# Two experts of 64 tokens in one gathered slot, and new places for the second layer's stages

## The chip, the cores and the metric

The kernel runs on one core of one Trainium2 chip. A core has TensorE (PE, matrix products into PSUM; "PEld" is its weight load), VectorE (DVE), ScalarE (ACT), GpSimd (POOL, which here issues the gathers) and SyncE (SP, which issues plain loads), and 16 DMA engines that move data between HBM and the on-chip SBUF. The metric is the device time of one execution in microseconds (us).

## The reference

Two transformer blocks on 512 tokens of width 1024, all in fp32. Block one mixes by a state-space model and sliding-window attention; block two by compressed, selected and windowed attention and a short convolution, with a modulation from a vector `c`. Each block ends in a product-key retrieval of experts ("PEER"), and that part moves nearly all the bytes:

```python
q = (xn @ w_q).reshape(B, S, PEER_HEADS, 2, PEER_QDIM // 2)
s = jnp.einsum('bshpd,hpkd->bshpk', q, sub_keys)
v_half, i_half = lax.top_k(s, PEER_TOPK)                 # top 16 of 128, twice a head
cand = v_half[..., 0, :, None] + v_half[..., 1, None, :]
top_s, top_c = lax.top_k(cand.reshape(B, S, PEER_HEADS, PEER_TOPK * PEER_TOPK), PEER_TOPK)
experts = i1 * PEER_NKEYS + i2                           # 8 heads x 16 = 128 experts a token
g = jax.nn.softmax(top_s.astype(jnp.float32), axis=-1)
...
u = expert_u[ec]                                         # 1024 numbers an expert
act = jax.nn.gelu(jnp.einsum('cd,ced->ce', xc, u).astype(jnp.float32))
return jnp.einsum('ce,ced->cd', gc * act, expert_v[ec])
```

512 tokens x 128 experts x 2 layers x 8 KB (a U row and a V row) are 1.07 GB of gathered rows.

## The kernel before, in words

The 512 tokens are 4 tiles of 128. Tiles 0 to 3 are layer 1, tiles 4 to 7 the same tokens in layer 2. The gathered part runs as one long row of 1024 **slots**, 128 a tile (`NSLOT`). A slot is one indirect DMA of 128 rows of 8 KB (U beside V) into a ring of 5 U and 10 V places, then:

- POOL issues the gather of slot s when the dot of slot s-5 has freed the U place and the V sum of slot s-10 the V place;
- DVE computes the **dot** of 128 U rows with the normalised tokens (line 396), one number a row;
- ACT applies gelu to two slots' numbers and scales an identity by them and by the gate (`weigh`, `gated`): `diag`;
- PE adds the weighted V rows into two PSUM banks (`vmm`, line 1596): the **V sum**. In the kernel before, row p of a slot belongs to token p, and four 64x64 products a slot are made, one in each quarter of the array:

```python
for c in range(2):
    for half in range(2):
        q = (half + c) % 2
        r = t.matmul(PA[half][64 * q:64 * q + 64, :], diag[64 * half:64 * half + 64, s % (2 * PAIR), :],
                     v_row(s)[64 * half:64 * half + 64, 512 * q:512 * q + 512], start=(k == 0),
                     stop=(k == 127), tile_position=(64 * half, 64 * q))
```

Between the slots, on the same engines, runs everything else: for each tile of layer 1 the **stages** norm, win (input projection), qk, mid (attention and state space), branch, route (query projection and scores) and top; for layer 2 the stages are done for a **pair** of tiles at once (pair 4 is tiles 4 and 5, pair 6 tiles 6 and 7): norm, win (24 blocks of weights), conv, cmp, att, wout, route. `top_part` finds the 16 best of one head of one tile in five parts (q = 0 to 3 on DVE, then `gates`), which write the indices `idx` and the gates `gate` of 16 slots.

Each engine runs its own program in order. What order that is, tables of slot numbers decide: `place(n, part, f)` gives the slot at which a stage (or a fraction f of it) of tile or pair n stands, and `pace` first issues the slots' work (`slots`) up to that number, then the stage's. `tops` and `exps` say behind which slot each part of a top-16 stands. So a stage is given a number of slots; if its work takes longer than the gathers of these slots, the slots wait, and the DMA engines run dry once the 5 slots of lead are used up. If it takes less, it is covered.

Weights come in blocks of 0.5 MB through 6 places (`wsl`), issued by SP in the order in which PE uses them. `Lane.wait_ge` puts a wait for a named mark into the engine's program.

In the kernel before, pair 4's stages start at slot 372, with the lengths of `L2_PARTS`, and pair 6's at slot 540, with the lengths times 1.85:

| | norm | win | conv | cmp | att | wout | route | end |
|---|---|---|---|---|---|---|---|---|
| pair 4, before | 372 | 378 | 408 | 414 | 432 | 460 | 469 | 480 |
| pair 4, changed | 360 | 367 | 395 | 403 | 424 | 459 | 475 | 491 |
| pair 6, before | 540 | 551 | 607 | 618 | 651 | 703 | 719 | 740 |
| pair 6, changed | 524 | 532 | 564 | 573 | 603 | 690 | 716 | 744 |

A pair needs what the tiles before it have left (pair 6 the sums of tiles 2 and 3, which end at slot 511), and must have its first indices by the slots that use them (512 and 768).

## Time and profile before

| | |
|---|---|
| runs before | 3383.36 us median of 3 (3370.70 to 3387.14) |
| profiled execution | 3388.79 us, of which the span from first to last instruction 3387.1 us |
| busy share of the span | PE 73%, DVE 69%, ACT 38%, POOL 33% |
| DMA | 1295.01 MB, mean 382 GB/s |

The profile is of one execution. Its time stands 5.4 us above the median of the runs. The view of stretches (windows) cuts the span at given times and shows for each stretch the busy time of each engine with the number of its instructions, TensorE's granted clock as a share of full speed, the busy share of the DMA engines and the rate. The cuts used here are the starts of the dots of the slots in the table above, found by counting the dots: pair 4's stages stand from 1490 to 1875 us, pair 6's from 2030 to 2650 us.

### The profile page before, as it was taken

The page shows a single profiled execution, that of the slowest core. Times are in us where ns is not written, and L with a number is a line of the kernel's source. Part 1 is how long each engine was busy: PE and PEld are TensorE (multiplying, and loading weights), DVE is VectorE, ACT ScalarE, POOL GpSimd, SP SyncE. Part 2 cuts the span into 40 slices and gives each one's busy share as a digit, 9 for nine tenths or more (in the row PEclk, how much of TensorE's full clock was granted, in tenths as well). Part 3 has the DMA queues.
Part 4 walks back from the last instruction along what each step waited for, and adds up shares of the span by engine and source line. Part 5 has one row for each costly group of instructions (what it writes and reads, how often), then busy time and mean ns, then how long its engine had stood idle before and what let it go on. Part 6 is the DMA issues. An engine that isn't in the chain of part 4 may idle for free.

```text
span 3387.1 us, 40572 instructions
## 1 busy us (share of the span) xinstructions
PE 2476.8 (73%) x14052; PEld 1057.2 (31%) x14052; DVE 2324.1 (69%) x5515; ACT 1299.8 (38%) x3580; POOL 1130.9 (33%) x1038
## 2 busy tenths in 40 slices
PE   8787778787787867969778658867888655555554
PEld 3443233223332233326444214532334211111111
DVE  6418784687947888375884676578985677677754
ACT  1113542444424444242582344235762333333322
POOL 0002342323433244242332343334333344444442
PEclk9698879888898988979888878987879877777777
DMA  7689999999999999999997999999989899999997
GB/s 226 192 307 407 417 382 409 404 395 416 411 402 418 416 406 410 403 401 385 409 358 297 367 419 414 418 382 419 340 321 356 352 416 418 418 412 412 419 414 325
DMA packets 214057, 1295.01 MB, mean 382 GB/s; under 512 B 26934, under 2 KB 30294, under 8 KB 82776
## 3 DMA queue, kind: packets, MB, share of 16 engines
q0 software_dynamic: 148320, 1076.50, 78.8%
q1 hardware_dynamic: 64860, 213.81, 16.9%
q8 instruction: 110, 1.80, 0.2%
q10 hardware_dynamic: 672, 2.12, 0.2%
q14 instruction: 95, 0.78, 0.1%
HBM read 1289.62 MB, written 2.71 MB: 382 GB/s over the span
## 4 chain that ended last, share of the span: by engine, by line
PE 33%; DMA 28%; DVE 19%; issue 10%; POOL 4%; ACT 3%; POOLq 0%; ACTq 0%; SPq 0%; DVEq 0%
DMA ring<-in_k_uv,idx 12%; PE ps L1596 10%; PE ps L1673 9%; DMA ring<-in_k_vu,idx 9%; DVE ring L396 8%; DMA wsl<-in_k_wu 7%; PE ps L1929 5%; POOL ring L2230 4%; PE ps L1939 2%; DVE big L449 2%; PE ps L1650 1%; PE ps L1820 1%; DVE pers L449 1%; ACT L1179 1%; PE ps L1766 1%
## 5 line engine op out<-in xcount | busy, mean ns | idle before, releaser
L1596 PE MATMUL ps<-ring,diag 64*64 64x512 f32 x8192 | 1266.1, 745 | 530.3 <-ACT diag L1179 511.1
L396 DVE CUSTOM_DVE_ANT_0 ring<-ring,xn 128x1024 f32<-128x1024 f32 x1024 | 1239.1, 1221 | 480.6 <-DMA ring<-in_k_vu,idx 247.4
L2230 POOL DMA_INDIRECT ring<-in_k_vu,idx x514 | 572.0, 1113 | 1200.1 <-DVE aw L396 710.2
L2230 POOL DMA_INDIRECT ring<-in_k_uv,idx x510 | 552.8, 1084 | 955.9 <-DVE aw L396 662.4
L1596 PEld LDWEIGHTS ps<-ring,diag 64*64 64x64 f32 x8192 | 314.8, 159 | 1316.4 <-ACT diag L1179 799.4
L1179 ACT ACTIVATE aw<-aw 128x2 f32<-128x2 f32 x512 | 103.9, 203 | 1158.0 <-DVE aw L396 1156.0
L1673 PE MATMUL ps<-wsl,xT 128*128 128x512 f32 x896 | 432.7, 627 | 41.7 <-DMA wsl<-in_k_wu 32.5
L1179 ACT ACT_TABLE_LOAD x316 | 405.4, 1283 | 11.4 <-DVE fin L423 5.2
L1179 ACT ACTIVATE diag<-gid,aw 128x64 f32<-128x64 f32 x1024 | 308.7, 341 | 219.5 <-PE ps L1596 203.1
L1179 ACT ACTIVATE gid<-ident,gate 128x64 f32<-128x64 f32 x1024 | 292.5, 332 | 0.0
L1673 PEld LDWEIGHTS ps<-wsl,xT 128*128 128x128 f32 x896 | 167.3, 197 | 304.2 <-issue 235.0
L1929 PE MATMUL ps<-pers,wsl 128*128 128x256 f32 x896 | 210.2, 395 | 16.5 <-DVE pers L454 8.9
L1929 PEld LDWEIGHTS ps<-pers,wsl 128*128 128x128 f32 x896 | 174.7, 198 | 65.6 <-issue 40.5
L1179 ACT ACTIVATE big<-ps 128x512 f32<-128x512 f32 (+4 forms) x58 | 30.5, 540 | 207.4 <-PE ps L1673 115.6
L1820 PE MATMUL ps<-pers,rowB 128*128 128x64 f32 x224 | 51.5, 423 | 74.1 <-DVE rowB L695 49.7
L396 DVE DVE_READ_ACCUMULATOR2_ANT aw<- 128x1 f32 x1024 | 84.8, 83 | 0.0
L1820 PEld LDWEIGHTS ps<-pers,rowB 128*128 128x128 f32 x224 | 48.9, 330 | 85.7 <-issue 85.7
L449 DVE TENSOR_TENSOR big<-ps,big 128x512 f32<-128x512 f32 x16 | 11.1, 692 | 79.5 <-PE ps L1673 79.5
L1673 PE MATMUL ps<-wsl,fin 128*128 128x512 f32 x128 | 60.4, 617 | 1.2 <-DMA wsl<-in_k_wu 1.1
L449 DVE TENSOR_TENSOR big<-big 128x512 f32<-128x512 f32 x68 | 47.1, 692 | 19.3 <-ACT big L1179 17.1
L1939 PE MATMUL ps<-wsl,pers 128*128 128x512 f32 (+1 forms) x128 | 51.1, 554 | 8.4 <-DVE pers L449 4.9
L1650 PE MATMUL ps<-ident,xr 128*128 128x128 f32 x144 | 27.4, 345 | 38.3 <-DVE xr L453 27.2
(249 smaller groups left out, 2174.4 us busy)
## 6 DMA issues: line engine op xcount, KB each, us to landing
wsl<-in_k_wu SPq DMA_DIRECT2D x342, 512.0 KB, 10.1
wsl<-in_k_wmod SPq DMA_DIRECT2D x48, 512.0 KB, 5.8
ring<-in_k_vu,idx POOLq DMA_INDIRECT x514
ring<-in_k_uv,idx POOLq DMA_INDIRECT x510
wsl<-in_k_wu SPq DMA_DIRECT2D x8, 280.0 KB, 13.2
hres<-in_x SPq DMA_DIRECT2D x4, 512.0 KB, 7.2
pers<-L1d POOLq DMA_DIRECT2D x8, 256.0 KB, 14.9
out<-fin ACTq DMA_DIRECT2D x4, 512.0 KB, 5.4
```

The lines of the kernel that those rows point to most:

```text
L396: V(v.tensor_tensor_reduce(u_row(s), u_row(s), xn[:, n % 3, :], 1.0, 0.0, ALU.mult, ALU.add, aw[:, b, k:k + 1]), ("dot", s))
L449: return v.tensor_tensor(out, a_, b_, op)
L1179: return a.activation(out, in_, f, **kw)
L1596: r = t.matmul(PA[half][64 * q:64 * q + 64, :], diag[64 * half:64 * half + 64, s % (2 * PAIR), :], v_row(s)[64 * half:64 * half + 64, 512 ...
L1650: r = t.transpose(PS[bank][:, at + j * 128:at + (j + 1) * 128], s_, ident[:, :])
L1673: r = t.matmul(PS[bank][:, 0:nn], lhsT(kk_), wsl[:, at % NWS, j, 0:nn], start=(kk_ == 0 and not offset), stop=(kk_ == nk - 1))
L1766: x = t.matmul(PS[2 + b][:, 256 * h + 128 * z:256 * h + 128 * z + 128], BT[32 * j:32 * j + 32, 4 * z + c, :], uT[32 * j:32 * j + 32, c, :] ...
L1820: x = t.matmul(PS[4 + h // 8][:, 64 * (h % 8):64 * (h % 8) + 64], PT1[:, r, 128 * k:128 * k + 128], v1[:, (n + 1 + k) % 2, 64 * g:64 * g + ...
L1929: r = t.matmul(PS[banks[c // 2]][:, 256 * (c % 2):256 * (c % 2) + 256], wsl[:, at % NWS, i, 128 * c:128 * c + 128], XT[:, kk_, :], start=( ...
L1939: r = t.matmul(PS[banks[j]][:, 0:nn], left(kk_)[:, 128 * j:128 * j + 128], wsl[:, at % NWS, i, 0:nn], start=(kk_ == 0), stop=(kk_ == nk - 1))
L2230: Q(p.indirect_dma_start(out=both_rows(s), out_offset=None, in_=tab, in_offset=bass.IndirectOffsetOnAxis(ap=idx[:, n % 2, k:k + 1], axis=0 ...
```

## The change

1. **Slots.** A slot now holds two experts of 64 tokens instead of one expert of 128. Of 16 slots of a head, the first 8 serve tokens 0 to 63 (rows 0 to 63 with one expert, rows 64 to 127 with another), the other 8 tokens 64 to 127. The V sum is 2 products of 128 rows, one in each half of the array's columns, instead of 4; the identity `ident2` folds both halves of the rows onto 64 tokens.
2. **Doubled tokens.** For that the dot needs the 64 tokens twice, in rows 0 to 63 and again in 64 to 127. `xd` holds two such copies for each of two tiles. `doubled_low` (DVE) and `doubled_high` (ACT) make them in route; for the second tile of a pair `doubled_late` makes them at its first slots, from `xr`.
3. **Indices and gates** of a head are written by three instructions instead of one (one of 128 rows, two of 64, since half of the tokens change rows).
4. **Places.** Layer 1: tiles 2 and 3 have mid 48 slots instead of 52, branch 13 instead of 14, route 10 instead of 11, so tile 3 starts at slot 238 instead of 244. Layer 2: the table above. The top-16s: tile 3's heads 2 to 7 stand 11 slots apart from 361 (before 12.5 from 374), so that they end before pair 4's attention; tile 4's heads 2 to 7 9.5 apart from 506 (14 from 500); tile 5's first four 11 apart from 563, and the others at 640, 666, 692 and 716 (before all eight 15 apart from 596); tile 6's first two 7.5 apart from 745 (8 from 741), the others 13 apart from 761 (14 from 760).
5. Tile 4's turned sum (`permute`, `finish`) moves from slot 645 to 691, behind pair 6's attention, its last step from 684 to 728, and the load of the last norm's gains goes behind other loads of SP. Some small buffers move.

```diff
-L1_PARTS = (("norm", 4), ("win", 25), ("qk", 7), ("mid", 52), ("branch", 14), ("route", 11), ("top", 15))
+L1_PARTS = (("norm", 4), ("win", 25), ("qk", 7), ("mid", 48), ("branch", 13), ("route", 10), ("top", 15))
...
-L2_PARTS = (("norm", 6), ("win", 30), ("conv", 6), ("cmp", 18), ("att", 28), ("wout", 9), ("route", 11))
-PAIR_AT = {4: (372, 1.0), 6: (540, 1.85)}
+L2_PARTS = {4: (("norm", 360), ("win", 367), ("conv", 395), ("cmp", 403), ("att", 424), ("wout", 459), ("route", 475),
+                ("top", 491)),
...
-        for n, h0, h1, x, step, d in ((3, 2, 8, 374, 12.5, 2.8), (4, 0, 2, 480, 7.5, 1.6), (4, 2, 8, 500, 14, 3.2),
-                                      (5, 0, 8, 596, 15, 3.4), (6, 0, 2, 741, 8, 1.8), (6, 2, 8, 760, 14, 3.2),
+        for n, h0, h1, x, step, d in ((3, 2, 8, 361, 11, 2.5), (4, 0, 2, 491, 7.5, 1.6), (4, 2, 8, 506, 9.5, 2.2),
+                                      (5, 0, 4, 563, 11, 2.5), (5, 4, 6, 640, 26, 4), (5, 6, 8, 692, 24, 4),
...
+        turn_at = {128 * n + 128 + VL + 1: n for n in range(8) if n != 4} | {691: 4}
+        last_at = {728: 4, 788: 5, 916: 6, NSLOT + VL + 4: 7}
...
-                if k == 0 and n >= 2:
-                    V.wait_ge("diag", 128 * (n - 1) - 1)
-                V(v.tensor_tensor_reduce(u_row(s), u_row(s), xn[:, n % 3, :], 1.0, 0.0, ALU.mult, ALU.add,
+                if k == 0:
+                    V.wait_ge("xb", n)
+                    if n >= 2:
+                        V.wait_ge("diag", 128 * (n - 1) - 1)
+                V(v.tensor_tensor_reduce(u_row(s), u_row(s), doubled(n, k // 8 % 2), 1.0, 0.0, ALU.mult, ALU.add,
                                          aw[:, b, k:k + 1]), ("dot", s))
 
+            def doubled_low(n):
+
+                X = doubled(n, 0)
+                V.wait_ge("X_t", n, 1)
+                V(v.tensor_copy(doubled(n, 1)[0:64, :], X[64:128, :]), ("xl", n))
+                V.wait_ge("xb0", n)
+                V.wait_own()
+                V(v.tensor_copy(X[64:128, :], X[0:64, :]))
+
+            def doubled_late(n):
+
+                V.stage("late")
+                V(v.tensor_copy(doubled(n, 0)[64:128, :], xr[0:64, :]))
+                V(v.tensor_copy(doubled(n, 1)[0:64, :], xr[64:128, :]), ("xl", n))
...
-                chained(lambda: ts(gate[:, n % 2, 16 * h:16 * h + 16], R["best"][:, h, :], R["zs"][:, h:h + 1], None,
-                                   ALU.mult, None), ("gate", n, h))
+                V.wait_own()
...
+                V(out(128, 0, 0, 0))
+                V.wait_own()
+                V(out(64, 64, 0, 0))
+                V(out(64, 0, 8, 64), ("gate", n, h))
...
-                for c in range(2):
-                    for half in range(2):
-                        q = (half + c) % 2
-                        r = t.matmul(PA[half][64 * q:64 * q + 64, :], diag[64 * half:64 * half + 64, s % (2 * PAIR), :],
-                                     v_row(s)[64 * half:64 * half + 64, 512 * q:512 * q + 512], start=(k == 0),
-                                     stop=(k == 127), tile_position=(64 * half, 64 * q))
+                half = k // 8 % 2
+                for q in range(2):
+                    r = t.matmul(PA[half][64 * q:64 * q + 64, :], diag[:, s % (2 * PAIR), :],
+                                 v_row(s)[:, 512 * q:512 * q + 512], start=(k in (0, 8)),
+                                 stop=(k in (119, 127)), tile_position=(0, 64 * q))
...
+            def doubled_high(n):
+
+                S.wait_ge("X", n)
+                S(act(doubled(n, 1)[64:128, :], doubled(n, 0)[64:128, :], ACT.Copy), ("xb", n), ("xb0", n))
```

How the tables move instructions is seen at two places. The first is DVE's order at the start of pair 4's attention. L396 (before) and L416 (changed) are the dots, L828 to L832 a part of a top-16 of tile 3, L449/L1039/L453 and L486/L1099/L490 one step of the softmax. Before:

```order
L396 ISA ring,aw<-ring,xn 128x1024
L396 ISA aw 128x1
L828 MAX rowB<-gt 128x8
L829 MAX_INDEX rowB<-rowB,gt 128x8
L830 MATCH_REPLACE rowB<-rowB,gt 128x128
L831 MAX rowB<-rowB 128x8
L832 MAX_INDEX rowB<-rowB 128x8
L396 ISA ring,aw<-ring,xn 128x1024
L396 ISA aw 128x1
L449 TENSOR_TENSOR pers<-ps,pers 128x512
L1039 TENSOR_REDUCE cols<-pers 128x4
L453 TENSOR_SCALAR cols<-cols 128x4
```

Changed:

```order
L416 ISA ring,aw<-ring,xd 128x1024
L416 ISA aw 128x1
L416 ISA ring,aw<-ring,xd 128x1024
L416 ISA aw 128x1
L486 TENSOR_TENSOR pers<-ps,pers 128x512
L1099 TENSOR_REDUCE cols<-pers 128x4
L490 TENSOR_SCALAR cols<-cols 128x4
L1110 COPY pers<-ps 128x512
```

The top-16 is gone from between the steps, and there are two or three dots a step instead of one or two.

The second place is PE's order in pair 4's wout. L1596 and L1689 are V sums (x4 a slot before, x2 a slot changed), L1650 and L1746 the turning of the normed heads, L1939 and L2035 the output projection, L1681 and L1777 a row spread over the partitions. Before:

```order
L1596 MATMUL ps<-ring,diag 64x512 x12
L1650 MATMUL ps<-ident,xr 128x128 x4
L1596 MATMUL ps<-ring,diag 64x512 x4
L1650 MATMUL ps<-ident,xr 128x128 x4
L1596 MATMUL ps<-ring,diag 64x512 x4
L1939 MATMUL ps<-wsl,pers 128x512 x8
L1596 MATMUL ps<-ring,diag 64x512 x4
L1939 MATMUL ps<-wsl,big 128x512 x8
L1681 MATMUL ps<-big,ones 128x512 x2
L1596 MATMUL ps<-ring,diag 64x512 x8
```

Changed:

```order
L1689 MATMUL ps<-ring,diag 64x512 x10
L1746 MATMUL ps<-ident,xr 128x128 x4
L1689 MATMUL ps<-ring,diag 64x512 x2
L1746 MATMUL ps<-ident,xr 128x128 x4
L1689 MATMUL ps<-ring,diag 64x512 x2
L2035 MATMUL ps<-wsl,pers 128x512 x8
L1777 MATMUL ps<-big,ones 128x512 x2
L1689 MATMUL ps<-ring,diag 64x512 x4
L2035 MATMUL ps<-wsl,big 128x512 x8
L1689 MATMUL ps<-ring,diag 64x512 x4
```

The same steps stand in the same order; between them there are now five, one, one, two and two slots where there were three, one, one, one and two.

## Rows read from the trace of the kernel before

**Rows 1.** The page: span, busy time, DMA rate in 40 slices, chain by engine.

```profile
span 3387.1 us, 40572 instructions
...
PE 2476.8 (73%) x14052; PEld 1057.2 (31%) x14052; DVE 2324.1 (69%) x5515; ACT 1299.8 (38%) x3580; POOL 1130.9 (33%) x1038
...
GB/s 226 192 307 407 417 382 409 404 395 416 411 402 418 416 406 410 403 401 385 409 358 297 367 419 414 418 382 419 340 321 356 352 416 418 418 412 412 419 414 325
...
PE 33%; DMA 28%; DVE 19%; issue 10%; POOL 4%; ACT 3%; POOLq 0%; ACTq 0%; SPq 0%; DVEq 0%
```

**Rows 2.** The view of stretches, one row a stage, columns in its first line.

```profile
core 0: us, PE busy (x) PEld busy (x) DVE busy (x) ACT busy (x) POOL busy (x), PEclk, DMA share, GB/s
...
396.00:527.00 131.00, 90.08 (x612) 45.23 (x608) 116.23 (x216) 55.23 (x167) 53.91 (x48) 0.79 0.98 394
...
1213.00:1347.00 134.00, 94.07 (x672) 45.65 (x668) 121.34 (x225) 56.43 (x176) 59.02 (x52) 0.81 1.01 412
...
1490.00:1506.00 16.00, 7.54 (x48) 3.24 (x48) 14.30 (x43) 11.87 (x34) 8.10 (x7) 0.87 1.01 417
1506.00:1624.00 118.00, 114.09 (x632) 77.25 (x632) 66.22 (x166) 36.84 (x106) 34.46 (x31) 0.97 1.01 381
1624.00:1689.00 65.00, 47.27 (x512) 26.63 (x512) 56.74 (x151) 31.68 (x78) 28.16 (x24) 0.82 1.01 408
1689.00:1772.00 83.00, 68.68 (x432) 37.92 (x428) 71.44 (x160) 67.68 (x169) 30.32 (x27) 0.83 0.93 355
1772.00:1875.00 103.00, 89.31 (x387) 47.65 (x380) 40.23 (x68) 27.20 (x68) 22.83 (x19) 0.92 0.81 301
1875.00:2030.00 155.00, 87.51 (x566) 23.57 (x562) 117.67 (x304) 62.75 (x191) 64.77 (x61) 0.81 0.98 402
...
2058.00:2233.00 175.00, 142.49 (x816) 84.99 (x815) 103.54 (x242) 54.19 (x175) 55.55 (x57) 0.92 1.01 415
2233.00:2344.00 111.00, 76.22 (x686) 31.50 (x686) 93.73 (x233) 50.62 (x141) 50.20 (x44) 0.80 0.97 393
2344.00:2521.00 177.00, 146.52 (x818) 70.31 (x814) 151.62 (x393) 129.46 (x270) 57.30 (x53) 0.84 0.88 333
2521.00:2650.00 129.00, 111.49 (x596) 56.65 (x592) 67.43 (x130) 46.48 (x129) 41.84 (x38) 0.93 0.85 336
...
2722.00:3332.00 610.00, 338.94 (x1936) 80.69 (x1936) 416.19 (x969) 200.54 (x668) 251.44 (x241) 0.76 1.01 416
```

**Rows 3.** The same stretches, the dots of line 396 alone (two instructions a dot).

```profile
1624.00:1689.00 65.00, 28.64 (x48) 0.82 1.01 408
```

**Rows 4.** The same stretches, the V sums of line 1596 alone (PE, then PEld).

```profile
1772.00:1875.00 103.00, 19.95 (x132) 4.03 (x124) 0.92 0.81 301
```

**Rows 5.** Timeline of PE: start, length, line; an fp32 product is two instructions.

```profile
1878.46 6.79 PE L1596 MATMUL ps<-ring,diag 64*64 64x512 f32 x60
```

**Rows 6.** Groups by line and shape on PE, with busy us and mean ns.

```profile
L1840 PE MATMUL ps<-wsl,cact 128*32 128x128 f32 x768 | 36.2, 349 | 14.6 <-DMA wsl<-in_k_wmod 12.3 <-DVE pers L449 2.1
...
L1650 PE MATMUL ps<-ident,xr 128*128 128x128 f32 x144 | 27.4, 345 | 38.3 <-DVE xr L453 27.2 <-DVE xr L449 7.6 <-ACT xr L1179 3.4
```

**Rows 7.** Groups by line and shape, DVE: parts of one head's top-16.

```profile
L828 DVE MAX8 pers<-pers 128x8 f32<-128x128 f32 x64 | 18.7, 292 | 2.0 <-ACT pers L1179 0.9
...
L828 DVE MAX8 pers<-pers 128x8 f32<-128x256 f32 x32 | 13.7, 428 | 1.1
...
L449 DVE TENSOR_TENSOR pers<-pers,iot 128x512 f32<-128x512 f32 x32 | 22.2, 693 | 1.1
...
L453 DVE TENSOR_SCALAR gate<-pers 128x16 f32<-128x16 f32 x32 | 7.5, 234 | 1.1
...
L871 DVE SCALAR_TENSOR_TENSOR idx<-pers 128x16 uint32<-128x16 f32 x32 | 5.6, 174 | 1.1
```

**Rows 8.** Groups by line and shape, DVE and ACT: single-source passes over 1024 columns.

```profile
L453 DVE TENSOR_SCALAR xr<-hres,st 128x1024 f32<-128x1024 f32 x6 | 4.6, 772 | 3.4 <-ACT st L1179 3.4
...
L1179 ACT ACTIVATE xr<-hres 128x1024 f32<-128x1024 f32 x14 | 14.7, 1050 | 68.8 <-DVE hres L449 58.0 <-DVE pers L449 8.4 <-DMA hres<-in_x 2.4
```

More of the change, by code:

```diff
@@ L24 @@
 END = NSLOT + VL + 6
-L1_PARTS = (("norm", 4), ("win", 25), ("qk", 7), ("mid", 52), ("branch", 14), ("route", 11), ("top", 15))
+L1_PARTS = (("norm", 4), ("win", 25), ("qk", 7), ("mid", 48), ("branch", 13), ("route", 10), ("top", 15))
 FIRST_PARTS = (("norm", 1), ("win", 24), ("qk", 6), ("mid", 48), ("branch", 13), ("route", 10), ("top", 15))
-L2_PARTS = (("norm", 6), ("win", 30), ("conv", 6), ("cmp", 18), ("att", 28), ("wout", 9), ("route", 11))
-PAIR_AT = {4: (372, 1.0), 6: (540, 1.85)}
+L2_PARTS = {4: (("norm", 360), ("win", 367), ("conv", 395), ("cmp", 403), ("att", 424), ("wout", 459), ("route", 475),
+                ("top", 491)),
+            6: (("norm", 524), ("win", 532), ("conv", 564), ("cmp", 573), ("att", 603), ("wout", 690), ("route", 716),
+                ("top", 744))}
 class Blank:
@@ L191, in build @@
         snk, o = carve(pers, o, 16)
-        mrow = [carve(pers, o + 128 * k, 128)[0] for k in range(2)]
-        bmod, o = carve(pers, o + 256, 4, 128)
         assert o <= PERS, o
@@ L211, in build @@
         av = xr
-        bmod2 = xn[:, 1, :].rearrange("p (a b) -> p a b", b=128)
+        bmod2 = xd[:, 2, :].rearrange("p (a b) -> p a b", b=128)
+        bmod, o = carve(xd[:, 3, :], 0, 4, 128)
+        cact, o = carve(xd[:, 3, :], o, 8, 32)
+        mrow = [carve(xd[:, 3, :], o + 128 * k, 128)[0] for k in range(2)]
         hn = cols2[:, 0:20]
@@ L259, in build @@
         nm2 = [cols2[:, 112 + 16 * j:128 + 16 * j] for j in range(2)]
[L260 to L261 removed]
+        SS = [carve(pers, at_route + 256 + 2048 * j, 16, 128)[0] for j in range(2)]
+        at_top = at_route + 256 + 4096
         def bank2(b):
@@ L1129, in route2 @@
                     V(v.tensor_copy(XT[:, 4:8, 128 * j:128 * j + 128], P3((5, 3)[j])), ("XT", n, 1))
+                pace(a, "route", 0.45)
+                V.stage("route")
+                doubled_low(a)
                 for b in range(2):
-                    pace(a, "route", 0.6 + 0.2 * b)
+                    pace(a, "route", 0.65 + 0.2 * b)
                     V.stage("route")
@@ L1206, in weigh, with doubled_late @@
                         gated(PAIR * g + PAIR + j)
+            def doubled_late(n):
+                S.stage("late")
+                S.wait_ge("X", n)
+                S.wait_ge("dot", 128 * (n - 1) - 1)
+                S(act(doubled(n, 0)[0:64, :], xr[0:64, :], ACT.Copy))
+                S(act(doubled(n, 1)[64:128, :], xr[64:128, :], ACT.Copy), ("xb", n))
             def evacuate(n):
@@ L1412, in norm2 @@
                     S.wait_ge("q_t", 3, 1)
+                pace(a, "norm", 0.0)
+                S.stage("norm")
+                if a == 6:
+                    S.wait_ge("xl", a - 1)
                 for j in range(2):
@@ L1545, in route2 @@
                 for j in range(2):
+                    pace(a, "route", 0.9 + 0.1 * j)
+                    S.stage("route")
                     S.wait_ge("scores", a + j)
```

163 lines of the change are left out of this document (104 added, 59 removed).

## The prediction

> **What bounds the kernel now.** I read the page first. No engine is above 73%, and the chain of what ended last is shared by PE (33%), DMA (28%), DVE (19%) and pure issue time (10%) [rows 1]: no single engine's work sets the time. The row of DMA rates over 40 slices tells more: most slices stand between 400 and 419 GB/s, and a few fall to 290 to 360 [rows 1]. So I next cut the span into stretches, one a stage. In the long stretch with nothing but gathers (2722 to 3332 us) the rate is 416 GB/s while DVE is busy 416 of 610 us and PE 339 [rows 2]: there the transfers are the bound. A slot is 128 rows of 8 KB, 1.049 MB, so at 416 GB/s it takes 2.52 us. I call 416 the full rate, and the **loss** of a stretch its length times (1 - rate/416). By [rows 2], in us:
>
> - mid of tile 1 (48 slots) 6.9; mid of tile 3 (52 slots) 1.3
> - pair 4: win 9.9, conv and cmp 1.3, att 12.2, wout and route 28.5, the 60 slots behind 5.2
> - pair 6: win 0.4, conv and cmp 6.1, att 35.3, wout and route 24.8
>
> Layer 2's stages lose 124 us, of which att, wout and route hold 101. Everywhere else the transfers run at their rate, and an engine that gets faster there gains nothing. The reader should see that in the four lossy stretches the rate falls while PE is busy 83 to 87% and DVE 39 to 86%: chains of short steps through PE, DVE and ACT take longer than the gathers of the few slots given to them.
>
> **The rule of the sum.** The number of slots is fixed. If a stage of length E with n slots gets n' slots and then lasts E', the time changes by (E'-E) - 2.52(n'-n), because the added slots are taken from stretches that run at full rate. E' is the larger of the transfer time T' = E - loss + 2.52(n'-n) and the chain's time. What an added slot costs a chain is bounded: nothing below, if its dot and V sum fit into idle time; above, a dot and a V sum. A dot is 28.64 us / 24 = 1.2 us [rows 3], a V sum 19.95 / 20 = 1.0 us in a chain-bound stretch [rows 4]; together 2.2 us, still under 2.52.
>
> **The V sum itself.** Back to back, 60 instructions, 7.5 slots, take 6.79 us, 0.91 us a slot [rows 5]: the four quarters run together. Whether two products of 128 rows side by side do so too, the kernel before does not show in this shape. The nearest row is line 1840, 128 rows in four column strips: 36.2 us for 768 instructions, 47 ns each, against 27.4 us for 144, 190 ns each, of the same 128 columns without strips [rows 6]. So strips with full rows run together. I take 0.91 us a slot again, no gain and no loss; the bound from the other side (the two run in turn) is +0.9 us a slot and is a rival below. The halved instruction count saves PE nothing that the transfers would let through.
>
> **More work on DVE.** One head's top-16 is ten passes over 128 columns (0.29), five over 256 (0.43), three over 512 (0.69), a 256-wide sum (about 0.42) and some fifteen small instructions, estimated at 2.2 us together: 9.7 us [rows 7]. The change adds two small writes of indices (0.17 by the row of 16 columns) and two of gates (0.23), 0.8 us: 10.5 us a head. The doubling adds two copies of 1024 columns on DVE (at most 0.77) and one or two on ACT (1.05) a tile [rows 8]. In route they stand beside the query projection on PE; without that cover they would cost some 1.5 us a tile. For tile 0 there are no slots yet, and I charge 1 us. The DVE share that mid reaches at nearly full rate is 121.34/134 = 0.905 [rows 2]; I take this as what DVE can be filled to.
>
> A rule speaks against the copies. In the stretch of pair 4's norm, where two such passes over 1024 columns run, the rate is 417 GB/s [rows 2]. The Trainium skill, "SBUF — State Buffer", section "SBUF: two separate sides", says that an fp32 copy within SBUF on VectorE shuts GpSimd out of the port over which it writes the descriptors of its DMAs, so that the DMA engines run dry. By the rule the 16 copies of 0.77 us would add 12 us to the sum; by the row they add none, since gathers are issued 5 slots ahead. I go by the row.
>
> **Stage by stage** (rates, lengths and busy times from [rows 2]):
>
> 1. Mids of tiles 2 and 3, 52 to 48 slots: tile 1's mid has this shape already and loses 6.9 where tile 3's loses 1.3. 2 x 5.6 = **+11** (0 to +20).
> 2. Win of pair 4, 30 to 28 slots: PE is busy 114 of 118 us, so the stage is PE's. E' = 118 - 2 = 116, T' = 108.1 - 5.0 = 103.1: **+3**.
> 3. Conv and cmp of pair 4, 24 to 29 slots, heads 11 slots apart for 12.5: DVE's 56.7 us are 28.6 of dots, 18.6 of 1.92 heads, 9.5 of the stages. Now 34.8 + 27.7 + 9.5 = 72.0, at 0.905 79.6 us, T' = 76.3: **+2**.
> 4. Att of pair 4, 28 to 35 slots, and the top-16 (1.3 heads, 12 us) gone from it: T' = 88.4; the chain is between 83 (less the heads) and 83 + 7 x 2.2 = 98.4. As DVE at 0.86 is the fullest engine and loses the heads, I take 1 us of loss: **-11** (-12 to -2).
> 5. Wout and route of pair 4, 20 to 32 slots: T' = 104.7; chain from 103 to 103 + 12 x 2.2 = 129.4. PE is busy 89 of 103 us and DVE 40, so I let the V sums lengthen the chain and not the dots: 115, loss 10: **-18** (-28 to -4).
> 6. The first heads of tile 4 and those behind: two heads at 7.5 slots need 19.5 us of DVE, 21.5 at 0.905, against 18.9 of gathers (20.7 before); six at 9.5 slots 24.2 against 23.9. **+3**.
> 7. Win of pair 6, 55 to 32 slots: pair 4's win is the measure, 118 + 2 = 120 against T' = 113.1: loss 7 for 0.4: **+6.5**.
> 8. Conv and cmp of pair 6, 44.4 to 39 slots, now with 3.55 heads: DVE 46.8 + 37.2 + 9.5 = 93.5, at 0.905 103.3 us; E was 111: -7.7 + 13.6 = **+6**.
> 9. Att of pair 6, 52 to 87 slots, two heads in it for 3.5: T' = 230; the chain is 177 + 35 x 1.2 - 14 = 205, at most 177 + 35 x 2.2 = 254. Covered, 1 us of loss left: **-34** (-35 to -11).
> 10. Wout and route of pair 6, 37 to 54 slots: T' = 147; the chain 129 + 17 = 146, at most 166. **-23** (-25 to -5). Tile 4's last steps, three passes of 1.2 us on DVE, now lie near here; DVE was busy 67 of 129.
> 11. Tile 0's route, before the first slot: **+1**.
>
> The loads that SP holds back (the last norm's gains behind tile 4's turned sum) are one of 0.5 MB, needed first at slot 728, and cost nothing. The later turning of tile 4 delays nobody: its PSUM banks are evacuated at slot 644 as before.
>
> Sum: 11+3+2-11-18+3+6.5+6-34-23+1 = -53.5. Against the execution profiled, 3388.8 gives 3335. The runs' median of 3383.4 gives **3330 us**, 1.6% less, and that is my number.
>
> **Rivals.**
>
> - *A: the slots fill what they free.* Dots and V sums stand in the chain of att, wout and route with their whole 2.2 us. Then points 4, 5, 9 and 10 give -2, -4, -11 and -5, and the rest +32.5: +10, 3394. For it: all engines run their program in order, so a slot's work does stand between two steps. Against: in win and in mid the slots are absorbed at 0.9 and more of an engine, and in wout and route DVE is busy under half the time. It gives no change that can be measured.
> - *B: the two products do not run together.* Each slot costs PE 0.9 us more. That decides where PE is nearly full: win, wout and route of both pairs, 28+32+32+54 = 146 slots, +131 us, less the 53: 3461, slower. The point from which it shows is a V sum of about 1.8 us a slot back to back. Against it: the strips of line 1840.
> - *C: the slack is enough everywhere.* All chains hide the slots (low ends of 4, 5, 9, 10: -100) and the compressed stages lose nothing: 3283. For it: the stretch of 2722 to 3332 us shows how little a slot disturbs. Against: tile 1's mid and pair 4's win, which do lose.
>
> **Chances.** My forecast (losses of layer 2 fall to about 70 us) 0.64; A 0.15; B 0.06; C 0.12; the rest for what no row shows. A measurement of this kernel tells about 0.5% (17 us) from no change. Forecast and C are faster by more, A mostly the same, B slower: faster 0.78, same 0.13, slower 0.09. The range goes from near C to where A begins, 3290 to 3375: it holds the forecast, most of C and a part of A.
>
> **What would show it.** The V sum of five or more slots at about 0.9 us a slot, with half the instructions. Rates of 410 and more in both att stretches; about 380 in wout and route of pair 4, 405 and more in pair 6's; below 400 in the win stretches, with PE busy above 0.95. Mids of tiles 2 and 3 near 394. The dots unchanged at 1.22 us, the gathers at 416 GB/s from slot 768. Wrong would be: a rate in att or wout that stays at 300 to 350 (A), V sums of 1.8 us (B), or a new dip where two heads stand close (conv and cmp of pair 6, slots 491 to 506).

## The result, and the profile after

The changed kernel takes **3361.56 us** (median of 18 runs, 3349.11 to 3378.85) where the kernel before, run beside it, takes 3382.88 us (18 runs, 3370.59 to 3396.89): ratio **0.9937, 95% interval 0.9922 to 0.9952**. It is 21 us faster, where 53.5 us were forecast. The profiled execution is 3354.14 us, 7 below its median, and that of before stood above its own. So the two profiles lie 34.4 us apart in span, and what I read from a pair of profiles is good to some 10 us. Below, a difference of kernels is given by ratios of runs, and only its place by profiles; 0.001 is 3.4 us.

The page of the changed kernel answers to [rows 1]: span and instructions, busy time of each engine, the DMA rate in 40 slices, two DMA queues (packets, MB, share of 16 engines' span), and the chain that ended last.

```profile
span 3352.7 us, 32695 instructions
...
PE 2460.7 (73%) x9956; PEld 1039.1 (31%) x9956; DVE 2395.3 (71%) x5787; ACT 1338.6 (40%) x3612; POOL 1142.0 (34%) x1038
...
GB/s 228 215 317 390 404 394 407 402 407 410 385 387 411 398 391 393 399 397 380 355 376 401 376 415 371 405 408 420 382 402 365 405 416 420 418 412 413 418 420 332
...
q0 software_dynamic: 148320, 1076.50, 79.6%
q1 hardware_dynamic: 64860, 213.81, 16.8%
...
PE 33%; DVE 26%; DMA 22%; issue 9%; ACT 4%; POOL 3%; SPq 0%; another core or an unknown queue 0%; POOLq 0%; ACTq 0%; DVEq 0%
```

The deep dips of layer 2 (290 to 360 GB/s) are mostly gone (the lowest slice there is now 355), but the slices of layer 1, 382 to 418 before, now read 385 to 411. And the chain has moved: DVE's share of it rose from 19% to 26%, DMA's fell from 28% to 22%, while DVE is busy 71 us longer. The kernel leans more on DVE than before.

The view of stretches, the same columns as [rows 2], cut at the dots of the changed kernel's slots: mids of tiles 2 and 3; then pair 4: win, conv with cmp, att, wout with route, and the slots behind up to win of pair 6; then pair 6: win, conv with cmp, att, wout with route; last the stretch of gathers alone.

```profile
795.00:928.00 133.00, 91.66 (x466) 47.40 (x466) 116.89 (x217) 55.79 (x170) 53.35 (x49) 0.78 0.99 395
1207.00:1337.00 130.00, 90.54 (x448) 44.44 (x446) 117.17 (x218) 54.49 (x169) 54.86 (x48) 0.82 0.99 397
...
1496.00:1616.00 120.00, 112.84 (x484) 76.71 (x484) 66.59 (x176) 34.62 (x98) 30.96 (x28) 0.96 0.97 368
1616.00:1698.00 82.00, 57.31 (x452) 27.86 (x452) 75.30 (x205) 38.30 (x97) 31.61 (x29) 0.80 0.93 370
1698.00:1794.00 96.00, 75.29 (x344) 38.26 (x344) 69.21 (x133) 72.68 (x188) 40.20 (x35) 0.82 0.96 382
1794.00:1903.00 109.00, 97.44 (x334) 48.90 (x332) 56.51 (x94) 34.76 (x98) 33.13 (x29) 0.91 0.97 378
1903.00:2017.00 114.00, 65.67 (x260) 20.59 (x260) 102.90 (x296) 61.79 (x162) 52.29 (x44) 0.79 1.00 409
2017.00:2133.00 116.00, 113.16 (x496) 76.19 (x496) 76.54 (x212) 38.05 (x109) 33.97 (x32) 0.98 0.97 385
2133.00:2235.00 102.00, 65.56 (x478) 29.05 (x480) 94.19 (x257) 45.18 (x124) 46.76 (x39) 0.79 1.00 404
2235.00:2465.00 230.00, 186.35 (x752) 80.70 (x750) 185.43 (x429) 173.35 (x371) 97.37 (x86) 0.83 0.99 402
2465.00:2631.00 166.00, 131.40 (x519) 62.01 (x516) 106.76 (x225) 65.32 (x184) 60.10 (x55) 0.89 0.95 379
2692.00:3300.00 608.00, 337.26 (x976) 76.73 (x974) 430.91 (x1030) 203.82 (x671) 256.75 (x240) 0.76 1.01 417
```

With the prediction's own rule, (E'-E) - 2.52(n'-n), each row is set against its row in [rows 2]. The stretch behind pair 4 is taken up to pair 6's win on both sides (before: 1875 to 2058, 71 slots; after: 114 us, 41 slots).

| Step | forecast | this profile |
|---|---|---|
| 1, mids; the whole of layer 1 | +11 (and tile 0's +1) | +16 (slot 360 at 1476, before slot 372 at 1490) |
| 2, win 4 | +3 | 120 - 118 + 5.0 = +7 |
| 3, conv and cmp 4 | +2 | 82 - 65 - 12.6 = +4.4 |
| 4, att 4 | -11 | 96 - 83 - 17.6 = **-4.6** |
| 5, wout and route 4 | -18 | 109 - 103 - 30.2 = -24 |
| 6, heads behind pair 4 | +3 | 114 - 183 + 75.6 = +7 |
| 7, win 6 | +6.5 | 116 - 175 + 59.2 = 0 |
| 8, conv and cmp 6 | +6 | 102 - 111 + 13.6 = +4.6 |
| 9, att 6 | -34 | 230 - 177 - 88.8 = -36 |
| 10, wout and route 6 | **-23** | 166 - 129 - 42.8 = **-6** |

The edges are whole microseconds and whole slots, so a row is good to 1 or 2 us. With some 5 us less behind pair 6 they make -37 us, where the profiles differ by 34. One step is far off (10), one by half (4); layer 1 and the stretches full of top-16s each cost a few microseconds more than forecast, and steps 5 and 7 came out better.

### The profile page after: what moved, and what is told of

It is laid out like the page before. It is cut to its first block, busy times and chain, and to the rows that moved or that the text cites. A ratio compares the mean times of both kernels' runs of the same rounds, so it can differ in the third digit from the quotient of the medians.

```text
span 3352.7 us, 32695 instructions
## 1 busy us (share of the span) xinstructions
PE 2460.7 (73%) x9956; PEld 1039.1 (31%) x9956; DVE 2395.3 (71%) x5787; ACT 1338.6 (40%) x3612; POOL 1142.0 (34%) x1038
## 3 DMA queue, kind: packets, MB, share of 16 engines
q0 software_dynamic: 148320, 1076.50, 79.6%
q1 hardware_dynamic: 64860, 213.81, 16.8%
## 4 chain that ended last, share of the span: by engine, by line
PE 33%; DVE 26%; DMA 22%; issue 9%; ACT 4%; POOL 3%; SPq 0%; another core or an unknown queue 0%; POOLq 0%; ACTq 0%; DVEq 0%
DMA ring<-in_k_uv,idx 11%; PE ps L1689 10%; DVE ring L416 10%; PE ps L1769 9%; DMA ring<-in_k_vu,idx 9%; PE ps L2025 5%; POOL ring L2329 3%; DMA wsl<-in_k_wu 3%; PE ps L2035 2%; DVE big L486 2%; ACT L1242 1%; PE ps L1916 1%; PE ps L1746 1%; DVE rowB L486 1%; DVE pers L486 1%
## 5 line engine op out<-in xcount | busy, mean ns | idle before, releaser
L1689 PE MATMUL ps<-ring,diag 128*64 128x512 f32 x4096 | 1248.6, 743 | 521.4 <-ACT diag L1242 483.4
L416 DVE CUSTOM_DVE_ANT_0 ring<-ring,xd 128x1024 f32<-128x1024 f32 x1024 | 1236.7, 1221 | 427.7 <-DMA ring<-in_k_vu,idx 230.7
L2329 POOL DMA_INDIRECT ring<-in_k_uv,idx x510 | 564.5, 1107 | 963.9 <-DVE aw L416 698.8
L1689 PEld LDWEIGHTS ps<-ring,diag 128*64 128x64 f32 x4096 | 297.6, 162 | 1301.5 <-ACT diag L1242 752.5
L416 DVE DVE_READ_ACCUMULATOR2_ANT aw<- 128x1 f32 x1024 | 84.5, 83 | 0.0
L1242 ACT ACTIVATE big<-ps 128x512 f32<-128x512 f32 (+4 forms) x58 | 30.2, 537 | 124.6 <-PE ps L1769 107.5
L1746 PE MATMUL ps<-ident,xr 128*128 128x128 f32 x160 | 33.9, 376 | 45.4 <-DVE xr L490 22.7
L486 DVE TENSOR_TENSOR big<-ps,big 128x512 f32<-128x512 f32 x16 | 11.1, 692 | 77.7 <-PE ps L1769 77.7
L486 DVE TENSOR_TENSOR big<-big 128x512 f32<-128x512 f32 x68 | 47.1, 692 | 19.3 <-ACT big L1242 17.1
L2185 PE MATMUL ps<-pers 128*128 128x64 f32 x320 | 48.0, 299 | 13.1 <-DVE pers L1110 13.1
```

What stands on the lines that cost most here:

```text
L416: V(v.tensor_tensor_reduce(u_row(s), u_row(s), doubled(n, k // 8 % 2), 1.0, 0.0, ALU.mult, ALU.add, aw[:, b, k:k + 1]), ("dot", s))
L486: return v.tensor_tensor(out, a_, b_, op)
L1242: return a.activation(out, in_, f, **kw)
L1689: r = t.matmul(PA[half][64 * q:64 * q + 64, :], diag[:, s % (2 * PAIR), :], v_row(s)[:, 512 * q:512 * q + 512], start=(k in (0, 8)), stop= ...
L1746: r = t.transpose(PS[bank][:, at + j * 128:at + (j + 1) * 128], s_, ident[:, :])
L2185: r = t.matmul(PS[4 + br][:, 64 * h:64 * h + 64], PT2[:, k % 2, at:at + 128], vsn[:, m, 128 * br + 64 * g:128 * br + 64 * g + 64], start=( ...
```

## What the experiments tell apart

**Slots or places.** The change is two things: new slots (two products, doubled tokens, three writes of indices and gates a head) and new places. I had put the whole effect on the places. Theory: the slots are neutral. Rival: the slots cost, and the places gain more than the total shows.

*old_places*: the new slots at the tables of before.

```diff
-L1_PARTS = (... ("mid", 48), ("branch", 13), ("route", 10), ("top", 15))
+L1_PARTS = (... ("mid", 52), ("branch", 14), ("route", 11), ("top", 15))
```
(likewise the two rows of `L2_PARTS`, the fractions within the stages, the top-16s, the turned sum of tile 4 and the load of the last norm's gains)

> The changed kernel with the old places: slots of 64 tokens x 2 experts and two products kept, but the stages, top-16s and fractions of layer 1 and 2 at the slots of before, tile 4's turning at slot 645. Theory (the slots' new layout is neutral, the time comes and goes with the places): within 6 us of the kernel before, 3377 to 3389. Rival (the doubled tokens and the extra small writes on DVE cost, and eat what the places give): 10 to 20 us slower than before, 3393 to 3403. V sums back to back 0.9 us a slot in both.

*four_products*: the old slots at the new places.

```diff
-                half = k // 8 % 2
-                for q in range(2):
-                    r = t.matmul(... diag[:, s % (2 * PAIR), :], v_row(s)[:, 512 * q:512 * q + 512], ...)
+                for c in range(2):
+                    for half in range(2):
+                        q = (half + c) % 2
+                        r = t.matmul(... diag[64 * half:64 * half + 64, ...], v_row(s)[64 * half:64 * half + 64, ...], ...)
```
(likewise one write of indices and one of gates a head, no doubled tokens)

> The changed kernel with the old slots: 128 tokens x 1 expert, four 64x64 products, no doubled tokens, one write of indices and of gates a head; all places as changed. Theory: within 6 us of the changed kernel, 3356 to 3368. Rival (the new slots cost): 10 to 20 us faster than the changed kernel, 3342 to 3352.

*pair6_new* and *pair4_new*: the new slots with only pair 6 (and the top-16s of tiles 4 to 7, those of tile 4 from its third head and 10 slots apart from slot 500) at its new place, and with only layer 1 and pair 4 at theirs. The fractions within the stages stay those of the change in both.

> The changed kernel with layer 1, pair 4 and the top-16s of tile 3 at their old slots; only pair 6's stages and the top-16s of tiles 4 (from the third head), 5, 6 and 7 at new ones. Theory (nearly all that was won is won in pair 6, and layer 1's shorter stages give back what pair 4's longer ones win): 25 to 35 us under the kernel before, 3348 to 3358, so no slower than the changed kernel. Rival (both halves gain, as forecast: 41 us in pair 6, 12 in the rest, each paid out by about 0.4): 15 us under before and 6 above the changed kernel, 3366 to 3370.

> The changed kernel with pair 6 at its old slots; layer 1, pair 4 and the top-16s of tiles 3 and 4 at new ones (tile 4's heads 14 slots apart). Theory: no gain, 3380 to 3390, with an idle DMA in layer 1 of 20 us and more where before it was 11, and in pair 4 of some 22 for 33. Rival (as forecast): 10 to 12 us faster than before, 3371 to 3373.

Measured: old_places 1.0033 (1.0017 to 1.0048); four_products 0.9873 (0.9846 to 0.9899); pair6_new 0.9903 (0.9877 to 0.9928); pair4_new 1.0001 (0.9985 to 1.0017). The new slots cost 0.0033 (11 us) at the old places and 0.0064 (22 us) at the new ones; neutral they are not. The places alone give 0.0127, 43 us. Within the new slots pair 6's places give 0.013 and those of layer 1 and pair 4 give 0.0032 by themselves, but once pair 6 stands, they take 0.0034 away again (the two intervals just touch): as measured, the halves don't add up.

**What in the slots costs.** Three candidates: the heads' added writes on DVE; the doubling copies, for which the prediction had cited a rule; the two 128-row products. The groups by line and shape on DVE of the changed kernel, answering to [rows 7] (busy us and mean ns of one):

```profile
L490 DVE TENSOR_SCALAR gate<-pers 64x8 f32<-64x8 f32 x64 | 17.9, 280 | 2.2
...
L490 DVE TENSOR_SCALAR gate<-rowB 64x8 f32<-64x8 f32 x64 | 15.1, 236 | 2.2
...
L928 DVE SCALAR_TENSOR_TENSOR idx<-pers 64x8 uint32<-64x8 f32 x64 | 10.3, 161 | 2.1
...
L928 DVE SCALAR_TENSOR_TENSOR idx<-rowB 64x8 uint32<-64x8 f32 x64 | 10.3, 161 | 2.1
...
L490 DVE TENSOR_SCALAR gate<-pers 128x16 f32<-128x16 f32 x32 | 7.5, 234 | 1.1
...
L928 DVE SCALAR_TENSOR_TENSOR idx<-pers 128x16 uint32<-128x16 f32 x32 | 5.6, 175 | 1.1
...
L423 DVE COPY xd<-xd 64x1024 f32<-64x1024 f32 x6 | 4.4, 732 | 0.2
```

The added writes (64x8) are 17.9 + 15.1 + 10.3 + 10.3 = 53.6 us, 0.84 a head; the 16 copies on DVE, of which the last line shows six, are some 11 us in all.

*writes_only*: four_products with two more writes of each kind, of the same values.

```diff
                 V(out(128, 0, 0))
+                V.wait_own()
+                V(out(64, 64, 0))
+                V(out(64, 0, 8), ("gate", n, h))
```

> The kernel of four_products (old slots, new places, 3346.6 us) whose heads write indices and gates in three instructions each, as the changed kernel does; the two added ones of 64 rows write the same values again, so the output stays the reference's. DVE theory: the price of the new slots (15 us between four_products and the changed kernel) is the DVE work put between dots; then this gives most of it back, 3354 to 3359. Port theory (the copies shut GpSimd out) and products theory (two products of 128 rows): 3346 to 3349, nothing.

*copies_only*: four_products with the four copies a tile and their waits, into a spare buffer.

```diff
+                V(v.tensor_copy(xd[0:64, 3 if n else 1, :], X[64:128, :]), ("xl", n))
+                V.wait_ge("xb0", n)
+                V(v.tensor_copy(xd[0:64, 3 if n else 1, :], X[0:64, :]))
```

> The kernel of four_products with the four doubling copies a tile on DVE and ACT and their waits, written into a buffer that nobody reads; the output stays the reference's. DVE theory: 16 copies of at most 0.77 us on DVE, hidden in part, 1 to 5 us, 3348 to 3352. Port theory: 10 us or more, 3357 or above. Products theory: nothing, 3346 to 3349.

*no_writes*: the changed kernel without the added writes. Half of the rows then hold experts and gates of other tokens, but as many rows are gathered.

```diff
-                V(out(128, 0, 0, 0))
-                V.wait_own()
-                V(out(64, 64, 0, 0))
-                V(out(64, 0, 8, 64), ("gate", n, h))
+                V(out(128, 0, 0, 0), ("gate", n, h))
```

> The changed kernel without the two added 64-row writes of indices and of gates a head: rows 64 to 127 (and the second half of the slots) then hold experts and gates of the wrong token, so the V and U rows that are fetched belong to other tokens; number and kind of the other instructions are as before. Theory (the writes are the whole price of the new slots): 0.985 to 0.989 of the kernel before, that is 3330 to 3345 us. Rival (the price lies in copies, waits or the two products and the writes only moved it in the old slots): 0.992 to 0.995, 3355 to 3365.

Measured: writes_only **0.9937** (0.9914 to 0.9961), copies_only 0.9888 (0.9868 to 0.9908), no_writes **0.9882** (0.9860 to 0.9903). Put into the old slots, the writes cost what the whole new layout costs; taken out of the new slots, they give 0.0055 back. Both ways it is 19 to 22 us for 54 us of DVE work, each good to some 10 us. The wait ahead of the added writes (`V.wait_own`) comes and goes with them and has no price of its own here. The copies add 0.0015 (5 us), less than the intervals tell from nothing. For the products nothing is left that the intervals would show, but no run has them alone: slots 372 to 424 last 191 us in the changed kernel, pair4_new and no_writes, and 186 to 188 in four_products, writes_only and copies_only, so a few microseconds there may be theirs. The rule of the Trainium skill, "SBUF — State Buffer", section "SBUF: two separate sides", would by the prediction's estimate have made the copies 12 us (0.0035); the runs lean to the row, but their intervals don't exclude it.

**Where DVE has no room.** If the price comes from tight places, it should fall where the stages have more slots. *mids52* gives layer 1 its old lengths and pair 4 what is then left (and sets tile 3's heads 10 slots apart).

```diff
-    4: (("norm", 360), ("win", 367), ("conv", 395), ("cmp", 403), ("att", 424), ("wout", 459), ("route", 475),
+    4: (("norm", 372), ("win", 378), ("conv", 406), ("cmp", 413), ("att", 432), ("wout", 463), ("route", 477),
```

> The changed kernel with layer 1 at its old lengths (mid 52, tile 3 from slot 244) and pair 4 in what is left: norm 372, win 378, conv 406, cmp 413, att 432, wout 463, route 477, end 491; tile 3's heads 10 slots apart from 373. Theory: the shorter stages of layer 1 cost the 11 us forecast and about as much again behind mid, more than pair 4 gains from its last 9 slots: 3348 to 3356. Rival: pair 4 needs every slot, 3362 to 3375.

*four_pair6* and *four_mids52* are the old slots at the places of pair6_new and of mids52.

> Old slots (four products) with only pair 6's places and the top-16s of tiles 4 to 7 new; layer 1 and pair 4 at their old places. If the two halves of the new places add up as with the new slots (pair6_new is 8 us below the changed kernel): 3338 to 3340. Rival: layer 1 and pair 4 suffer only from the added DVE work of the new slots, and without it their new places pay: 3347 to 3358.

> Old slots (four products) at the places of mids52. Theory: the writes cost where DVE is fullest, in the shortened stages of layer 1 and pair 4; with these lengths restored the old slots win little, 0.985 to 0.989, as mids52 (0.988). Rival: the price of the writes adds up whatever the places are: 0.0064 below mids52, 0.980 to 0.983.

*pair6_no_writes* and *mids52_twice* were made because one pair of these disagreed with the rest.

```diff
                 V(out(64, 64, 0, 0))
+                V(out(64, 0, 8, 64))
+                V.wait_own()
+                V(out(64, 64, 0, 0))
                 V(out(64, 0, 8, 64), ("gate", n, h))
```
(mids52_twice; the same for indices. pair6_no_writes is pair6_new with the edit of no_writes.)

> pair6_new without the two added 64-row writes of indices and of gates a head; half of the rows then hold experts and gates of the wrong token. If the writes cost everywhere (as at three other placements): 0.0055 to 0.007 below pair6_new's 0.9903, 0.983 to 0.985. If their price depends on the places, as the pair four_pair6 and pair6_new says (0.9906 and 0.9903): 0.989 to 0.991.

> mids52 with the added 64-row writes made twice (the second time with the same values): 54 us more of DVE work in the heads, once more what the change added. If every microsecond put between dots costs about a third of itself, with no free room: mids52's 0.9882 plus 0.005 to 0.007, 0.993 to 0.995. If the first 54 us already used up what room DVE had: 1.0 or more. If there is room at these places: 0.987 to 0.990.

| | places of the change | places of mids52 | places of pair6_new |
|---|---|---|---|
| new slots | 0.9937 | 0.9882 (0.9861 to 0.9903) | 0.9903 |
| old slots | 0.9873 | **0.9811** (0.9790 to 0.9833) | 0.9906 (0.9881 to 0.9930) |
| new slots, no added writes | 0.9882 | | 0.9878 (0.9856 to 0.9900) |
| new slots, added writes twice | | 0.9959 (0.9943 to 0.9975) | |

Three things follow. First, mids52 is 0.0055 (19 us) below the changed kernel: my theory held for the sign, and it won more than I had expected. Second, at these roomier places the new slots cost as much as before, 0.0071, and the writes made twice cost 0.0077 more. The theory that they would be hidden there fell: each time some 25 us, the second time for 54 us of DVE work alone. Third, at the places of pair6_new no price shows (0.9903, 0.9906, 0.9878, all within their intervals; the last lies between the two ranges that had been expected for it). There pair 4's stages are short again; whether their stalls leave the writes room elsewhere was not tried, and that column stays open. Against four_pair6 the places of the change pay 0.0033 with the old slots, where with the new ones they cost 0.0034. That would say that what layer 1 and pair 4 can bear depends on DVE's work, as that run's second expectation had it, but each of the two is about as large as its interval. With the old slots mids52's places beat both others clearly, with the new ones only those of the change.

The view of stretches of mids52: mids of tiles 2 and 3, att of pair 4, wout with route of pair 4; and below it the whole of layer 1's slots and of pair 4, once for the changed kernel and once for mids52.

```profile
797.00:935.00 138.00, 96.28 (x484) 48.00 (x484) 121.91 (x226) 58.35 (x180) 59.55 (x53) 0.79 1.00 407
1215.00:1351.00 136.00, 96.66 (x456) 45.64 (x456) 121.69 (x226) 57.88 (x178) 59.04 (x53) 0.77 1.01 411
1703.00:1788.00 85.00, 67.68 (x336) 34.90 (x332) 64.78 (x126) 70.15 (x178) 37.12 (x31) 0.90 0.96 384
1788.00:1892.00 104.00, 90.04 (x316) 46.78 (x316) 51.04 (x86) 32.87 (x88) 30.96 (x26) 0.93 0.94 361
```

```profile
280.00:1476.00 1196.00, 940.48 (x3313) 370.43 (x3311) 901.39 (x2150) 475.36 (x1271) 403.00 (x359) 0.87 0.99 400
1476.00:1903.00 427.00, 351.43 (x1648) 195.41 (x1648) 286.08 (x660) 194.85 (x516) 144.43 (x130) 0.87 0.96 375
```

```profile
279.00:1496.00 1217.00, 951.18 (x3362) 374.06 (x3360) 917.35 (x2178) 483.34 (x1301) 421.94 (x372) 0.87 1.00 403
1496.00:1892.00 396.00, 329.72 (x1600) 187.96 (x1600) 269.96 (x635) 189.44 (x488) 134.16 (x118) 0.90 0.97 374
```

Layer 1 takes 21 us longer in mids52 and holds 12 slots more, worth 30.2: 9 us won. Pair 4 is 31 us shorter and holds 12 slots less: it gives up 30.2 us of transfers and loses nothing. (Together that is 10 of the 14 us by which the two profiles differ.) In att the last four slots of 35 cost 96 - 85 = 11 us, 2.8 each, more than a slot's transfer; in wout and route four of 32 cost 5, so those did pay. So the twelve slots given to pair 4 bought nothing taken together, and layer 1 had paid for them.

The traces also show where the writes are paid. Between mids52 and mids52_twice only the number of added writes, and of the waits ahead of them, differs. Slots 372 to 767 and 768 to the last in mids52 (its layer 1 stands above):

```profile
1496.00:2678.00 1182.00, 925.30 (x4200) 464.31 (x4200) 889.69 (x2203) 594.89 (x1505) 452.43 (x397) 0.86 0.98 390
2678.00:3323.00 645.00, 362.93 (x1034) 81.83 (x1032) 449.02 (x1056) 212.08 (x706) 270.43 (x251) 0.75 1.01 415
```

and layer 1 and the same two in mids52_twice:

```profile
278.00:1508.00 1230.00, 948.96 (x3362) 370.93 (x3360) 936.01 (x2273) 482.95 (x1301) 422.29 (x371) 0.87 0.99 399
1508.00:2702.00 1194.00, 937.94 (x4198) 471.26 (x4200) 909.12 (x2302) 595.79 (x1505) 449.34 (x397) 0.85 0.97 386
2702.00:3348.00 646.00, 364.54 (x1036) 82.71 (x1032) 460.27 (x1112) 212.01 (x706) 264.81 (x251) 0.75 1.00 414
```

In layer 1, 19 us more of DVE work cost 13 us of time, in layer 2's stages 19 cost 12, and behind slot 768, where the writes of 14 of the 64 heads stand, 11 cost 1. One profile of each leaves a stretch good to a few microseconds, but the three make the 26 us that the runs show, and the other kernels agree: at the places of the change slots 0 to 371 take 1226 or 1227 us in the three that have the writes (the changed kernel, pair4_new, writes_only) and 1213 to 1220 in the three that don't (four_products, copies_only, no_writes), and all sixteen kernels take 644 to 648 us from slot 768 to the last dot. So the price is a matter of place after all: beside stages the writes cost more than half of their time, beside gathers alone they cost nothing that shows. DVE's mean share does not tell the two apart: in mids52 it is busy 75% of layer 1 and 70% of the gathers' stretch. What does was not tested.

**The join of wout and route.** Step 10 missed by 17 us. The timeline of DVE there (slot 716; start, length) shows a part of it, and under it the view of waits of 2541 to 2575 us (us in total, times, longest), both of the changed kernel:

```profile
2540.66 1.22 DVE L416 CUSTOM_DVE_ANT_0 ring<-ring,xd 128x1024 f32<-128x1024 f32 x1 [1.26 <-DMA ring<-in_k_uv,idx]
...
2544.20 0.69 DVE L486 TENSOR_TENSOR hres<-hres,xr 128x512 f32<-128x512 f32 x1
2544.81 1.21 DVE L1171 SCALAR_TENSOR_TENSOR big<-xT,big 1x1024 f32<-1x1024 f32 x1
2546.11 0.15 DVE L491 TENSOR_SCALAR st<-st 128x1 f32<-128x1 f32 x1
2546.30 0.17 DVE L501 RECIPROCAL st<-st 128x1 f32<-128x1 f32 x1
2549.97 1.41 DVE L1180 SCALAR_TENSOR_TENSOR xd<-hres,st,ps 128x512 f32<-128x512 f32 x2 [3.50 <-PE ps L1777]
2551.41 1.22 DVE L486 TENSOR_TENSOR xd<-xd,rowB 128x1024 f32<-128x1024 f32 x1
2552.55 1.22 DVE L416 CUSTOM_DVE_ANT_0 ring<-ring,xd 128x1024 f32<-128x1024 f32 x1
```

```profile
POOL ring L2329 <- DVE aw L416: 18.7, 4, 10.5
PEld ps L1777 <- DVE big L1171: 14.0, 1, 14.0
PE ps L1777 <- DVE big L1171: 13.1, 1, 13.1
```

Between the dot that ends at 2541.9 and the next at 2552.6 DVE makes none. The four residual updates, the gains' row (line 1171), the wait for PE to spread that row (3.5 us) and the scaling all stand at one slot number, and POOL waits up to 10.5 us at once for a U place to come free. *mids52_spread* takes the join apart, and *four_mids52_spread* does so with the old slots.

```diff
                 for b in range(2):
+                    if b:
+                        pace(a, "wout", 0.85)
...
+                        V(v.scalar_tensor_tensor(ln_row, sc_row, 1.0, ln_row, ALU.add, ALU.mult), ("lnf", a))
...
                     rstd(n, "r", 8 * j + 1, D)
+                    if j == 0:
+                        pace(a, "route", 0.06)
...
                     V.wait_ge("lnr_p", a)
```

> mids52 with the join of wout and route spread on DVE: the last norm's gains (one row, 1.2 us) move ahead of the last residual updates, and one slot's dots (two in pair 6) stand between the first root mean square and the scaling that waits for PE. Theory: the stretch without a dot at slot 716 (10.6 us) empties the DMA queue, 7 us idle there and 3 to 5 at pair 4's join; half or more comes back, 3 to 8 us, 0.986 to 0.987. Rival: the next wait behind takes it, 0.988 or more.

> mids52_spread with the old slots and four products. If all three gains add up: 0.978 to 0.981; if the writes are hidden at these places: 0.985 to 0.987, as mids52_spread.

Measured: 0.9866 (0.9846 to 0.9887) and **0.9805** (0.9784 to 0.9826), against 0.9882 and 0.9811 without it: 5 and 2 us, within the intervals, so by time alone nothing is shown. The stretch points to a small gain. Wout with route of pair 6, first in mids52, then in mids52_spread:

```profile
2450.00:2615.00 165.00, 131.08 (x518) 61.51 (x514) 106.24 (x223) 64.47 (x181) 62.51 (x55) 0.89 0.95 380
```

```profile
2449.00:2612.00 163.00, 131.77 (x522) 62.66 (x518) 107.05 (x225) 65.85 (x183) 59.77 (x56) 0.89 0.98 390
```

The DMA share rises from 0.95 to 0.98 and the stretch gets 2 us shorter, of 165; by the same count of dots it falls from 167 to 161 us between four_mids52 and four_mids52_spread. One profile of each leaves it at a few microseconds: the join is a part of step 10's miss, and not most of it.

four_mids52_spread beats both kernels: 3318.2 us against 3384.1 of before in the same runs, 2.0% less; four_mids52 (3323.4) is as good within the intervals.

## Why the prediction was right or wrong

The sign was right and so was the mechanism of the places: slots moved into att, wout and route of layer 2 fill the queue, and the places alone are worth 43 us, not far from 53.5. Of the 32 us between forecast and result the new slots hold 22 and the places 10, each good to some 10 us. The size was wrong because of the following.

**More work on DVE: the step that failed.** It sized the added work rightly (0.8 us a head forecast, 0.84 measured), but charged it only where I had DVE's fill in a sum (steps 3, 6 and 8) and nowhere in layer 1 or from att of pair 6 on. Silently I took it that where the transfers run at their rate, an engine that gets slower loses nothing. writes_only and no_writes put 19 to 22 us on the added writes, over a third of their time, and mids52_twice another 26 on the second set. Behind slot 768 the assumption held (11 us of work, 1 of time). In layer 1, where I had called the rate full as well, it failed (19 us of work, 13 of time). A dot frees the U place for which POOL waits, so what stands ahead of a dot can delay a gather even where DVE is idle a quarter of the time; that this is how the writes cost is argued and not shown.

**Step 10, wout and route of pair 6.** I took the chain as 129 us plus one microsecond a slot. It lasted 166, the high end that the step named: 129 + 17 x 2.2 = 166. Here rival A was right; the slots filled what they freed. The join is a small reason; the rest is not settled. PE is busy 131 of the 166 us and DVE 107, so neither is full by itself. DVE's added work is not the reason, here or in step 4. The stretches of four_products, which has the old slots at the same places, are as long, first att of pair 4, then wout with route of pair 6:

```profile
1689.00:1786.00 97.00, 74.48 (x494) 38.87 (x491) 69.43 (x133) 73.14 (x188) 39.30 (x35) 0.86 0.97 387
2457.00:2623.00 166.00, 134.52 (x747) 64.26 (x744) 103.33 (x214) 64.87 (x183) 61.52 (x56) 0.88 0.96 382
```

The price of 2.2 us that bounds a slot was itself too low: the row of [rows 4] counts 132 instructions, eight a slot by [rows 5], so it holds 16.5 V sums and not 20, and one is 1.2 us.

**Step 4, att of pair 4.** "As DVE at 0.86 is the fullest engine and loses the heads, I take 1 us of loss" was wrong: 96 us instead of 89. The seven added slots lengthened the chain by 13 us, nearly all they could bring (2.8 us each for the last four), again rival A, which gave this step -2 (it measured -4.6). In pair 6 the same argument held (step 9: 230 us, forecast 231).

**Losses taken from the rate alone.** I called the whole gap to 416 GB/s a loss. In att of pair 4 before, the rate of 355 stood beside a DMA share of 0.93 [rows 2]: of 12 us of "loss" only (1.01 - 0.93) x 83 = 6.6 were idle engines, and slots can fill only those. In win of pair 4, share 1.01 at 381 GB/s, none were. By the share, layer 2's stages had about 80 us to win and not 124.

**Right:** step 1 (395 and 397 GB/s in the mids, 394 forecast), though with the stages around them layer 1 lost 16 and not 12 us; step 8 (102 us, 103.3 forecast); step 9; step 5, which came out 6 us better, since an added slot cost its chain even less than I let it. Step 7 was too dark: win of pair 6 took 116 us and not 120, and by the rule of the sum 120 us would have been +4 and not +6.5. Of the signs that were named, the 410 GB/s in both att stretches and the 405 in wout and route of pair 6 did not come: they read 382, 402 and 379.

**The V sum.** Right. The timeline of PE in the changed kernel, four instructions a slot:

```profile
1909.51 2.80 PE L1689 MATMUL ps<-ring,diag 128*64 128x512 f32 x12
...
1976.89 3.65 PE L1689 MATMUL ps<-ring,diag 128*64 128x512 f32 x16
```

Three slots in 2.80 us, four in 3.65: 0.91 to 0.93 a slot, as in [rows 5] with twice the instructions. V sums of two slots that follow a pause take up to 3.7 us, in both kernels; over the whole execution they keep PE busy 1248.6 us, before 1266.1. Rival B is out; so is C, since att of pair 4 and the mids did lose.

## What to carry to other kernels

Price every small instruction that a change puts between the steps that refill the transfer queue, even where its engine is busy only 70% of the time. Here the added writes cost between a third and a half of their own duration, more than that beside stages and next to nothing beside gathers alone, and their duration came from their number more than from their size. Count as winnable only what the DMA share shows as idle, not the gap between a rate and the best rate. And before slots are given to one stage, read what the stage that gives them loses: pair 4 gained nothing from twelve of its slots taken together, which cost layer 1 nine microseconds.
